# Two pads of a two-block transformer kernel resized: the normalised activations move from 32 to 64 bytes past a multiple of 128 in SBUF

## What was changed

The pad ahead of `hh` grows from 8 to 16 float32 per partition (32 to 64 bytes), and the pad behind the small tiles shrinks from 40 to 32 (160 to 128 bytes). So `hh`, `hl`, `ident`, `ones` and all constants and small tiles up to `gain2` move up by 32 bytes; the weight buffers, `x`, `big` and the work area stay where they were. No instruction, size or order changes.

```diff
         s9.close()
-        sb("_apart_from_weight_rows", [P, 8])
+        sb("_apart_from_weight_rows", [P, 16])
         hh = sb("hh", [P, KC, T], F32R)
         hl = sb("hl", [P, KC, T], F32R)
         ident = sb("ident_sb", [P, P])
...
         gain2 = sb("mid_and_attention_gain", [P, KC])
-        sb("_work_apart_from_weight_rows", [P, 40])
+        sb("_work_apart_from_weight_rows", [P, 32])
         W = 22912
         s1 = ExitStack()
         work = sb("work", [P, W], where=s1)
```

## The computation

```python
h = rmsnorm(x, attn_norm_g[l]); z = h @ w_in[l]              # projections and gates
...
h2 = rmsnorm(x, mlp_norm_g[l])
x = x + jnp.square(jax.nn.relu(h2 @ w_ff1[l])) @ w_ff2[l]    # up, down
...
for layer in range(DEPTH_2):
    hn = rms_norm(h, attn_norm[layer])                        # into a_w_qkv or b_w_in
    ...
    h = h + swiglu(rms_norm(h, ffn_norm[layer]), ffn_w_gu[layer], ffn_w_down[layer])
```

## Baseline

| what | us |
|---|---|
| median time of 3 runs | 977.08 |
| lowest and highest | 977.01, 977.18 |
| span of the profiled execution | 975.6 |
| TensorE matmul (PE) busy | 960.9 (98%) |
| TensorE weight load (PEld) busy | 937.1 (96%) |
| VectorE (DVE) busy | 685.0 (70%) |
| ScalarE (ACT) busy | 554.9 (57%) |
| GpSimd (POOL) busy | 180.1 (18%) |

### Its profile

The page is one execution under the profiler, slowest core; times in us unless marked ns, Lnnn a source line. Parts: engine busy times, 40 slices in busy tenths (PEclk is TensorE's granted clock), DMA queues, the critical chain, the costliest instruction groups (busy, mean ns, idle before and its releaser), DMA issues.

```text
span 975.6 us, 21821 instructions
## 1 busy us (share of the span) xinstructions
PE 960.9 (98%) x8118; PEld 937.1 (96%) x8118; DVE 685.0 (70%) x1302; ACT 554.9 (57%) x1059; POOL 180.1 (18%) x214
## 2 busy tenths in 40 slices
PE   8999999999999999999999999999999999999997
PEld 8899999999999999999999999999989999999885
DVE  6799758787765556888767766577687867667543
ACT  6576765566663435777454454457784754454442
POOL 8000000633434443000111221220200011211000
PEclk9999999999999999999999999999999999999999
DMA  9835424545566557525676658673163466673651
GB/s 277 210 104 174 130 87 155 193 155 191 177 196 210 194 173 193 153 77 141 188 198 176 192 160 234 198 183 121 48 208 92 131 189 179 194 193 115 208 182 56
DMA packets 206192, 161.80 MB, mean 166 GB/s; under 512 B 8703, under 2 KB 193636, under 8 KB 206118
## 3 DMA queue, kind: packets, MB, share of 16 engines
q1 hardware_dynamic: 202816, 153.83, 52.2%
q0 software_dynamic: 2880, 6.59, 3.5%
q10 hardware_dynamic: 422, 0.37, 0.1%
HBM read 158.67 MB, written 2.10 MB: 165 GB/s over the span
## 4 chain that ended last, share of the span: by engine, by line
PE 90%; DVE 5%; ACT 4%; issue 1%; DMA 1%; DVEq 0%; SPq 0%; ACTq 0%
PE bank L668 25%; PE bank L670 25%; PE bank L669 25%; PE bank L988 4%; PE bank L976 2%; DVE w_lo L2062 2%; ACT work L1619 1%; ACT w_hi L1421 1%; PE bank L960 1%; PE bank L961 1%; PE bank L963 1%; PE bank L782 1%; DVE work L2278 1%; DMA work<-x_in 1%; ACT big L1633 1%
## 5 line engine op out<-in xcount | busy, mean ns | idle before, releaser
L2062 DVE TENSOR_TENSOR w_lo<-raw,w_hi 128x1024 fp32r<-128x1024 f32 (+2 forms) x302 | 358.5, 1192 | 176.6 <-ACT w_hi L1421 174.1
L668 PE MATMUL bank<-hh,w_hi 128*128 128x256 f32 x1360 | 384.1, 282 | 0.7 <-ACT work L1582 0.4
L670 PE MATMUL bank<-hh,w_lo 128*128 128x256 f32 x1360 | 380.7, 280 | 0.0
L669 PE MATMUL bank<-hl,w_hi 128*128 128x256 f32 x1360 | 380.5, 280 | 0.0
L1421 ACT ACTIVATE w_hi<-raw 128x1024 fp32r<-128x1024 f32 (+2 forms) x302 | 302.7, 1020 | 121.8 <-PE bank L670 120.4
L668 PEld LDWEIGHTS bank<-hh,w_hi 128*128 128x128 f32 x1360 | 256.2, 188 | 1.8 <-issue 1.2
L669 PEld LDWEIGHTS bank<-hl,w_hi 128*128 128x128 f32 x1360 | 256.2, 188 | 0.2
L670 PEld LDWEIGHTS bank<-hh,w_lo 128*128 128x128 f32 x1360 | 256.0, 188 | 0.0
L3020 POOL TENSOR_TENSOR hidl<-work,hidh 128x256 f32 (+1 forms) x76 | 82.3, 1082 | 339.4 <-ACT hidh L1731 339.4
L668 PE MATMUL bank<-hidh,w_hi 128*128 128x256 f32 x496 | 139.0, 280 | 0.0
L669 PE MATMUL bank<-hidl,w_hi 128*128 128x256 f32 x496 | 138.6, 279 | 0.0
(11 more groups left out here) (358 smaller groups left out, 1300.4 us busy)
## 6 DMA issues: line engine op xcount, KB each, us to landing
raw<-ffn_w_gu_in SPq DMA_DIRECT2D x88, 512.0 KB, 4.9
raw<-w_ff_in SPq DMA_DIRECT2D x64, 512.0 KB, 4.4
raw<-w_in_in SPq DMA_DIRECT2D x24, 512.0 KB, 6.1
raw<-ffn_w_down_in SPq DMA_DIRECT2D x44, 256.0 KB, 3.4
raw<-b_w_in_in SPq DMA_DIRECT2D x14, 512.0 KB, 6.7
raw<-ffn_w_down_in SPq DMA_DIRECT2D x16, 384.0 KB, 4.2
raw<-a_w_qkv_in SPq DMA_DIRECT2D x10, 512.0 KB, 4.6
raw<-ffn_w_down_in SPq DMA_DIRECT2D x16, 320.0 KB, 3.4
```

Source lines behind the costliest of these rows:

```text
L668: pe.matmul(o, ah, bh, start=start, stop=False)
L669: pe.matmul(o, ah, bl, start=False, stop=False)
L670: return pe.matmul(o, al, bh, start=False, stop=stop)
L2062: dve.tensor_tensor(tile_view(w_lo, n), raw_view(n), tile_view(w_hi, n).bitcast(F32), ALU.subtract)\
```

## Expected

TensorE was taken as the bound, its 4,080 hh/hl matmuls worth 4.1 us per nanosecond. No pace change gave 977.0 us; 3 ns more each gave 989, 2 ns less 969; range 966 to 989.

## Timing with the edit

The kernel needs nearly the same time, 0.39% more.

The kernel became slower: 980.89 us, the median of 3 runs (980.76 to 981.68), against 977.08 us. The ratio is 1.0039 with a 95% interval of 1.0024 to 1.0055, so 3.8 us were lost.

A forecast was written before the change was run, and what follows sets the result against it.

The forecast's parts named there:

- one rival on each side: hh/hl matmuls: slower, 3 ns each, 989 us (over 0.2% slower: 0.32); faster, 2 ns less overhead, 969 us (over 0.2% faster: 0.32).
- no change: Whole kernel: the likeliest case, 977.0 us; chance of staying within 0.2% 0.36.
- TensorE bounds the kernel here: Where the change acts, TensorE is busy 98% of the span and carries 90% of the chain of waits.
- Each nanosecond of pace is worth 4.1 us: Some 4,080 matmuls streaming hh and hl, about 475 us, all on the path: 4.1 us per nanosecond of pace.
- If any distance is enough, 64 bytes reads as 32 does: Streaming reads of hh and hl against weight loads: the new distance costs nothing, time stays at 977 us; within 0.2%: 0.36.
- Collide more at 64 bytes and give back 3 ns, 12 us: Streaming reads against weight loads: 3 ns lost on each of 4,080 matmuls, 12 us, ending at 989 us; slower: 0.32.
- Ten nanoseconds of overhead that a better place could take back: Matmuls of hh and hl: 116.3 ns against an estimated 106.7 for 256 columns; 10 ns, at most 41 us in all.

## Review

### Why the prediction was wrong

The forecast was no change, 977.0 us, in a range of 966 to 989 whose ends were one rival on each side. The measured 980.89 us lies inside only because the range is wide; the step that led to "no change" failed.

**What cost the time.** The kernel lost 3.8 us because the matmuls that stream the normalised activations start every 117.8 ns in place of 116.7 when their operand lies 64 instead of 32 bytes apart from the weights, counted from a multiple of 128. The mean distance of about 4,035 steady starts grew by 0.90 ns, which is 3.6 us. Moving the activations alone took 981.72 us beside 977.64, the whole loss. Moving everything from the weights on by the same 32 bytes, so that the activations lie where the change put them but 32 bytes apart from the weights again, took 977.67 us beside 977.64, no loss. With the weights at 32 and the activations at 96 bytes, 64 apart once more, the long sequences ran at 117.8 ns again and the median was 981.46 us beside 977.57; at the same 96 bytes with the weights where they were, they took 120.0 ns and the kernel 989.67 us. So a relative place counts, not the place of the activations by itself.

That it is the place against the weights is in part argued. The tiles `x` and `big` and the work area moved along with the weights in both versions, so these runs do not separate them. Another product of the kernel before speaks for the two operands of the matmul: `kh` and `kl` lie 32 bytes past a multiple of 128, as the activations did, but stream past `qs`, which lies level with them.

```profile
419.94 0.28 PE L960 MATMUL bank<-kh,qs 128*128 128x256 f32 x1
...
421.48 0.28 PE L961 MATMUL bank<-kl,qs 128*128 128x256 f32 x1
```

These are 13 distances in 1.54 us, and the 84 steady distances of this product (100 to 130 ns) have a mean of 119.4 ns in place of 116.7. With the activations at 128 bytes, level with the weights if the count is modulo 128, two of the three long sequences took 118.7 ns and one 120.0.

**TensorE bounds the kernel here: right.** The stretch from 800 to 900 us was at 100% busy before and after, at the full clock and without idle time before the matmuls. That is why 1 ns on a matmul shows in the time at all.

**Each nanosecond of pace is worth 4.1 us: right.** The change lost 3.8 us for 0.90 ns, 4.2 us for one; with the activations at 96 bytes the mean pace of 119.93 ns, 3.2 ns more, cost 12 us, 3.7 us for one. The pace of 116.3 ns that the prediction took from a count in 100 us is a little short, since the count includes matmuls that only reach into the stretch; by the starts it is 116.7.

**If any distance is enough, 64 bytes reads as 32 does: this step failed.** It took the two reads as either at the same offset, and in each other's way, or apart, and free. The pace differs with each distance: 116.7 ns at 32 bytes in most sequences, 117.8 at 64, 120.0 at 96, and 118.7 to 120.0 at 128. Nothing in the trace of before spoke for a distance of 64, since every sequence with these weights had 32 bytes, so "no change" was a guess where no row had the price. What the trace did hold, the starts of `kh` and `kl` past `qs`, pointed to a price for the place, some 3 ns a matmul.

**Collide more at 64 bytes and give back 3 ns, 12 us: right direction, wrong size.** The matmuls did become slower, on the path that the prediction named, by 0.90 ns each and 3.8 us in all. The 3 ns were read from `kl` with `qs` (282 ns against 279 to 280), and these lie level: it was the price of another place. With the activations at 128 bytes the mean pace was 2.3 ns slower and the kernel took 986.19 us beside 977.57, 8.6 us more. The length of a record is also a poor measure of the pace. Over the change the mean lengths moved by 0.3 ns at most in the groups of the activations, while the distance between starts grew by 0.90; at 96 bytes they grew by 2 to 3 ns, and the distance by 3.2. That the two reads collide was not shown by any run.

**Ten nanoseconds of overhead that a better place could take back: not shown.** This was an estimate at one column a cycle, 106.7 ns for 256 columns. No long sequence ran faster than 116.7 ns; one of 47 matmuls, at 64 bytes with the weights at 32, ran at 113.4. In the kernel before, `kh` and `kl` also stream 128 columns past the same 128x128 tiles, and start every 112 ns, where 256 columns take 119.4. So half the columns save 7.6 ns there, and the columns alone are not what sets that pace.

**What else was tested.** The small tiles that moved along (identity, ones, root, columns) gave 978.86 us beside 977.64 when moved alone, ratio 1.0006 with an interval of 0.9987 to 1.0024. Six of the ten runs lie above all but one of the kernel before, so they may cost about 1 us of their own; the activations moved without them show the whole loss. The longer stretch at the lower clock at the start, 6.8 against 3.4 us in the profiled executions, can have cost that one execution at most 1.7 us, and the version with the activations alone lost its 4 us with 3.4 us of it. At the same mean granted clock, 0.997, the kernel after took 980.76 and 980.89 us, and the kernel before 977.10 to 977.64 in its forty later runs.

**What stays open.** Why the distance sets the pace isn't shown, nor that 128 bytes is the period with which it counts. TensorE loads the next 128x128 of weights while the activations stream (the record of a load takes 0.19 us, and one starts every 0.12 us), and the runs show that a relative address matters; in which part the two meet, no record tells. The Trainium skill, page "TensorE: Matmul & The Clock Gate", section "Step-by-step: what each phase is for", says that TensorE has two independent SBUF read ports and that "Loading the next tile's weights doesn't steal SBUF read bandwidth from the running matmul." If the two reads had nothing to do with each other, their relative place would be free; the traces here differ from that, with 116.7 to 120.0 ns for the same instructions, and the measurement decides. Open too is what makes a sequence at 32 bytes take 117.8 ns now and then.

### What to carry to other kernels

Where TensorE is the bound with a weight load behind every matmul, the address of the streaming operand against that of the weights, counted from a multiple of 128 bytes, is worth a sweep: of the four places tried here 32 bytes apart was the best, and 64, 96 and 128 cost 0.4, 1.2 and 0.8%. Keep such a distance by name when other tiles are added ahead of the operands, since a pad that shifts one side loses it while a shift of both keeps it. Read the pace from the starts of the matmuls over a long sequence; the busy share was 100% at every pace, and the mean length of a record did not show the 0.8% that the pace lost here.

### What the runs showed that was not expected

A sequence of matmuls falls into one pace and keeps it, over a thousand matmuls in the longest ones. The distances between starts then repeat, for example 121, 113, 116, 117 ns over and over at 116.7, and 118, 117, 118 at 117.8 with 64 bytes. At 32 bytes both paces exist, but the 117.8 there has another pattern, such as 118, 119, 116, 119, 119, 116, so the two may not have one cause. The kernel before itself has a sequence of hidh at the worse one; the timeline of TensorE, the first and the fortieth of a row:

```profile
356.73 0.28 PE L670 MATMUL bank<-hidh,w_lo 128*128 128x256 f32 x1
...
361.32 0.28 PE L670 MATMUL bank<-hidh,w_lo 128*128 128x256 f32 x1
```

39 distances in 4.59 us, 117.7 ns, where the neighbouring sequences of the same stage took 116.7. With the activations alone moved, one sequence of hidh, 192 matmuls whose operand had not moved, even took 120.0 ns. At a distance of 64 bytes the nine longest sequences of hh in three kernels all ran at 117.8. In the version with the small tiles alone the execution that was profiled had the two sequences of 1,043 matmuls and one of 528 at 117.8: 1.1 ns times 2,614 is 2.9 us, and nearly that much lies between its 980.12 us and the 977.3 us of the kernel before's better runs. So part of the spread between runs of one kernel is probably the pace into which its long sequences fall; there is a trace of one execution of each kernel. Another part goes with the granted clock: of 21 runs of the kernel before, those at 0.997 took 977.24 to 977.64 us, and the one at 0.986 took 986.42.
